# The final norm's gain, kept as columns and spread by products of ones with scaled identities at the opening of each group

## The diff under test

The gain is laid out on the host as columns: partition p of column c holds entry 128 c + p. It is loaded once, at the end of the queue's work in the phase of expert rows alone, into a small buffer that is kept for the rest of the kernel. At each opening ScalarE writes eight diagonal 128x128 matrices, the identity scaled by one column each, into the first 1,024 columns of the buffer `work`, ahead of its squares. TensorE then multiplies a 128x128 matrix of ones with each of the eight, into the same two banks as before. The load of the row at each opening is gone, and with it the row's place in `affine`.

```diff
@@ peer_stage, sync @@
                     sp.dma_start(keys[:, :, :], ...).then_inc(keys_loaded, 16)
+                sp.dma_start(m.final_columns[:, :], A["final_columns"]).then_inc(m.final_loaded, 16)
@@ group_stage @@
-        affine, ones = sb("affine", [FINAL_AT + 1, D]), sb("ones", [FINAL_AT + 1, P])
+        affine, ones = sb("affine", [SHIFT_AT + 1, D]), sb("ones", [P, P])
...
+        final_diag = work.rearrange("p a e c -> p (a e c)")[:, 0:D]
@@ group_stage, sync @@
-                sp.dma_start(affine[FINAL_AT:FINAL_AT + 1, :], A["final_g"].unsqueeze(0)).then_inc(final_loaded, 16)
                 for n in range(2):
                     load_block(n)
@@ group_stage, tensor @@
                 pe.wait_ge(ones_ready, 1)
-                pe.wait_ge(final_loaded, 16)
-                spread(FINAL_AT, GAIN_BANK).then_inc(affine_ready, 1)
+                pe.wait_ge(final_ready, KC)
+                for c in range(KC):
+                    made = nc.tensor.matmul(ps[:, GAIN_BANK + c // 4, c % 4 * P:(c % 4 + 1) * P], ones[:, :], final_diag[:, c * P:(c + 1) * P],
+                                            start=True, stop=True)
+                made.then_inc(affine_ready, 1)
@@ group_stage, scalar @@
                 nc.scalar.preload_act_table_set("natural_log_exp_and_others")
+                act.wait_ge(m.final_loaded, 16)
+                for c in range(KC):
+                    nc.scalar.activation(final_diag[:, c * P:(c + 1) * P], m.ident[:, :], ACT.Copy, scale=m.final_columns[:, c:c + 1]).then_inc(final_ready, 1)
                 for n, t in enumerate(tiles):
                     made = nc.scalar.activation(mix[:, n, :], m.x[:, t, :], ACT.Square, accum_out=inv[:, n:n + 1])
@@ persistent @@
+    m.final_columns, m.final_loaded = sb("final_columns", [P, KC]), nc.alloc_semaphore("final_loaded")
@@ laid_out @@
+    named["final_columns"] = named.pop("final_g").reshape(KC, P).T
```

More of the change, by code:

```diff
@@ L1857 @@
 STICK, SPARSE = 0, 1
-GAIN_AT, SHIFT_AT, FINAL_AT = 0, 32, 64
+GAIN_AT, SHIFT_AT = 0, 32
 FIRST_COL = {STICK: {"q": QA, "k": KA, "g": GA, "v": VA}, SPARSE: {"q": QB, "k": KB, "g": GB, "v": VB}}
@@ L2051, in group_stage @@
         gate_step, gate_ready, gated = sem("gate_step"), sem("gate_ready"), sem("gated")
-        ones_ready, final_loaded, affine_ready = sem("ones_ready"), sem("final_loaded"), sem("affine_ready")
+        ones_ready, final_ready, affine_ready = sem("ones_ready"), sem("final_ready"), sem("affine_ready")
+        final_diag = work.rearrange("p a e c -> p (a e c)")[:, 0:D]
         added, var_ready, inv_step, inv_ready, scaled, normed = sem("added"), sem("var_ready"), sem("inv_step"), sem("inv_ready"), sem("scaled"), sem("normed")
```

## The computation

```python
def rmsnorm(x, g, eps=1e-6):
    x32 = x.astype(jnp.float32)
    y = x32 * lax.rsqrt(jnp.mean(x32 * x32, axis=-1, keepdims=True) + eps)
    return (y * g.astype(jnp.float32)).astype(x.dtype)

def first_block(x, mem, ..., final_g):
    for l in range(DEPTH):
        ...
        hf = rmsnorm(x, norm_ffn_g[l])
        x = x + peer_ffn(hf, w_pq[l], sub_keys[l], peer_u[l], peer_v[l])
    return rmsnorm(x, final_g)

def second_block(x, ...):
    h = x
    for layer in range(DEPTH_2):
        h = hybrid_layer(h, ...)   # ends in layer_norm(ALPHA * x + y, ln_g, ln_b)
    return h
```

## Where the time went without the edit

| | |
|---|---|
| median of 3 runs | 2926.8 us |
| these runs | 2915.02, 2926.8, 2928.5 us |
| the profiled execution | 2910.94 us, span 2909.2 us |
| granted TensorE clock, mean of the span | 0.899 |
| busy share | TensorE 83%, VectorE 60%, ScalarE 31%, GpSimd 43% |
| openings of the three groups | at 1607, 2129 and 2597 us |

### Its profile

The page is one execution under the profiler, slowest core; times in us unless marked ns, Lnnn a source line. Parts: engine busy times, 40 slices in busy tenths (PEclk is TensorE's granted clock), DMA queues, the critical chain, the costliest instruction groups (busy, mean ns, idle before and its releaser), DMA issues. The chain is left out here.

```text
span 2909.2 us, 30949 instructions
## 1 busy us (share of the span) xinstructions
PE 2414.1 (83%) x9839; PEld 1608.1 (55%) x9839; DVE 1745.2 (60%) x3659; ACT 903.1 (31%) x1736; POOL 1254.6 (43%) x947
## 2 busy tenths in 40 slices
PE   6997999968985988988888897799747565669897
PEld 4776878856763444433333575466435444446665
DVE  3444220013224998888895776977788798865151
ACT  3443222233322222222221344244334323323232
POOL 2321554433322234343436646665655776710000
PEclk9998999988997999999989898799778777869998
DMA  4321332232128899999999999999989999974643
GB/s 160 101 69 42 96 109 87 58 130 87 43 82 321 317 367 415 415 418 395 390 418 411 406 405 391 354 407 358 358 331 408 407 407 409 408 278 169 225 173 143
DMA packets 292060, 797.80 MB, mean 274 GB/s; under 512 B 22237, under 2 KB 143733, under 8 KB 259157
## 3 DMA queue, kind: packets, MB, share of 16 engines
q0 software_dynamic: 110592, 536.92, 46.3%
q1 hardware_dynamic: 181333, 259.25, 25.4%
HBM read 787.26 MB, written 14.07 MB: 275 GB/s over the span
## 5 line engine op out<-in xcount | busy, mean ns | idle before, releaser
L1355 POOL DMA_INDIRECT gathered<-in_peer_u,experts x256 | 321.7, 1257 | 217.2 <-DVE group_dots L2664 148.7
L1716 PE MATMUL peer_banks<-gathered,peer_diags 128*128 128x512 f32 x720 | 341.3, 630 | 50.9 <-ACT peer_diags L1771 50.8
L78 PE MATMUL group_banks<-group_x_t,group_ring 128*128 128x128 f32 (+1 forms) x2016 | 337.0, 330 | 20.4 <-ACT group_key_i L2504 8.1
L2680 DVE SCALAR_TENSOR_TENSOR x_res<-gathered,group_weights,x_res 128x1024 f32<-128x1024 f32 x256 | 330.5, 1291 | 10.4 <-DMA gathered<-in_peer_v,experts 5.1
L1353 POOL DMA_INDIRECT gathered<-in_peer_v,experts x256 | 288.6, 1127 | 109.7 <-issue 74.7
L78 PEld LDWEIGHTS group_banks<-group_x_t,group_ring 128*128 128x128 f32 x2016 | 304.0, 206 | 50.9 <-ACT group_x_t L2489 8.4
L2664 DVE CUSTOM_DVE_ANT_0 gathered<-gathered,late_nat 128x1024 f32<-128x1024 f32 x256 | 312.2, 1222 | 8.9 <-DMA gathered<-in_peer_u,experts 7.0
L1337 POOL DMA_INDIRECT gathered<-in_peer_rows,experts x180 | 195.8, 1088 | 271.0 <-PE peer_banks L1716 240.5
L1716 PEld LDWEIGHTS peer_banks<-gathered,peer_diags 128*128 128x128 f32 x720 | 143.6, 203 | 238.2 <-issue 238.2
L1811 DVE CUSTOM_DVE_ANT_0 peer_product<-gathered,early_nat 128x1024 f32<-128x1024 f32 x180 | 214.7, 1222 | 40.6 <-DMA gathered<-in_peer_rows,experts 40.5
L2299 PE MATMUL group_banks<-group_ring,group_x_t 128*128 128x512 f32 x512 | 227.5, 599 | 0.5 <-DMA group_ring<-in_weights 0.5
(11 more groups left out here) (381 smaller groups left out, 4395.8 us busy)
## 6 DMA issues: line engine op xcount, KB each, us to landing
group_ring<-in_weights SPq DMA_DIRECT2D x270, 512.0 KB, 8.3
mixer_wq<-in_w_in SPq DMA_DIRECT2D x24, 512.0 KB, 4.2
mixer_wk<-in_w_in SPq DMA_DIRECT2D x24, 512.0 KB, 5.5
peer_w<-in_w_pq SPq DMA_DIRECT2D x8, 1024.0 KB, 17.2
diff_wv<-in_w_in SPq DMA_DIRECT2D x8, 512.0 KB, 4.1
conv_wb<-in_w_in SPq DMA_DIRECT2D x8, 512.0 KB, 4.1
merge_w<-in_w_conv_out SPq DMA_DIRECT2D x8, 512.0 KB, 4.0
merge_w<-in_w_attn_out SPq DMA_DIRECT2D x8, 512.0 KB, 3.9
```

What stands on the lines that cost most here:

```text
L78: last = nc.tensor.matmul(out, lhsT, rhs, start=n == 0, stop=n == len(pairs) - 1)
L1355: nc.gpsimd.indirect_dma_start(m.gathered[:, slot, 0:D], None, A["peer_u"], bass.IndirectOffsetOnAxis(ap=at, axis=0)).then_inc(m.u_loaded[ ...
L1716: last = nc.tensor.matmul(ps[:, ACC[unit % 2] + half, :], diags[:, r % DIAGS, :], row_buffer(m, r)[:, D + half * BANK:D + (half + 1) * BAN ...
L2680: nc.vector.scalar_tensor_tensor(out=m.x[:, t, :], in0=row_buffer(m, r)[:, D:2 * D], scalar=weights[:, lot % bg.RING, n % bg.LOT:n % bg.LO ...
```

## Forecast, written ahead of the run

The prediction took VectorE's scaling of x, waiting for the spread gain at the group openings, as what counts: 2.4 us later at the last less 0.4 at the first, about 2 us slower, giving 2928 us, range 2914 to 2940.

## On the chip

The edit saved 0.57% of the run time.

The change made the kernel faster: median 2902.21 us (2896.53 to 2910.48, 8 runs) against 2917.03 us (2915.02 to 2928.5, 8 runs), a ratio of 0.9943 with a 95% interval of 0.9925 to 0.996. That is about 15 us less, where 2 us more had been forecast from the three runs known then (median 2926.8 us). The changed kernel was timed again later, beside the experiments, and there the ratio was 0.9983 (0.997 to 0.9995), about 5 us.

A forecast was written before the change was run, and what follows sets the result against it.

The forecast's parts named there:

- the openings alone: At the three group openings: later and earlier starts of VectorE's scaling sum to about 2 us slower, 0.07%.
- 2.4 us more at the last: Last group's opening: TensorE waits for ScalarE's table load and eight diagonals, so VectorE's scaling begins about 2.4 us later.
- 0.4 less at the first: First group's opening: the row landed late, ScalarE's diagonals come sooner, so the scaling begins perhaps 0.4 us earlier.
- nothing else was moved but a small load and every buffer behind the new columns: Outside the openings: only a small load early on and the later buffers move; no time was added for either.
- The rival named in the prediction: Openings and gathers: earlier first start and weights issued first save a few us each, to about 2918 us; no separate chance.
- VectorE in the second: Second group's opening: VectorE waited only 0.50 us, for the inverse root, the gain long spread, so nothing changes.

## Review

### Why the prediction was wrong

**The main cause is an address.** The change adds 32 bytes per partition ahead of all later SBUF buffers. That moves the buffers that the expert rows are gathered into from 224 past a multiple of 256 onto one. An unused buffer of 32 bytes in the old kernel did the same and nothing else, and made it 11 us faster (2909.79 against 2921.33 us, ratio 0.9962, 0.9946 to 0.9978); the full change moved 32 bytes further lost the gain (2924.77 us, ratio 1.002). Put back on the old addresses, as counted from a multiple of 256, with 224 unused bytes, the change took 2928.46 us, and without them 2915.22 on the same chip. The new place, byte 37376, is a multiple of 512 as well; whether 256 or 512 is what counts was not tested. Why the chip moves rows faster to such a place is not shown either.

**Where it was won.** From the first gather of expert rows to the first opening the gathers set the pace: the DMA engines were busy 0.97 of 729.5 us, and the stretch shortened when the gathers got faster and the engines' work stayed as it was. With the buffers on multiples of 256 the gathers' ceiling rose from 421 to 427 GB/s, the share of their 8,192-byte packets that took 309 ns or less rose from 30% (51% at 128 past) to between 94% and 96%, and the stretch fell to between 716 and 722 us in the three executions seen there; in the four seen 32, 128 or 224 past a multiple it was between 726.8 and 729.5. Moving the main buffer of gathered rows alone, with everything else at its old place, gave 722.7 us and a ratio of 0.9978. VectorE's products on those rows stayed at 1.22 us and TensorE's at 592 ns (medians), so it is the writing of the rows that got faster and not the reading by the engines. The same place won nothing in the groups behind. There the rate rose too, from about 408 to about 418 GB/s in most slices between 2140 and 2560 us, and the DMA engines were busy for nearly the whole time either way; yet from the first opening to the last it took 987 to 997 us with the buffers past a multiple and 985 to 1001 with the main buffer on one, four executions each.

**The step that failed.** The prediction added up the openings alone, 2.4 us more at the last and 0.4 less at the first, and then said that nothing else was moved but a small load and every buffer behind the new columns. The thing that decided the time, the move of every buffer, stands in that sentence and was put at nothing; it measured 11 us less. Moving the destination of a stream that keeps the DMA engines busy 0.97 of 700 us needed a price before it could be left out: 1% of that stretch is 7 us, three times what the openings were reckoned at. The two addresses follow from adding up the buffers that are allocated ahead; the price of a place past a multiple of 256 stood in no row of the old kernel's trace, and it took the run with the unused buffer to find it. A smaller part of the miss is the start: 2928 us was reckoned from a median of three runs, 2926.8 us, and eight runs of the same kernel gave 2917.03.

**The rival named in the prediction** had the gathers run ahead because the first opening starts earlier and the weights are issued first. The gathers did run faster, but before that opening, and with the old openings too. It gave 2918 us for another reason; that a second timing of the change gave 2915.22 us, near it, is luck.

**The openings** were sized roughly right by the stretches they were read from. VectorE's scaling in the last opening was forecast 2.4 us later and came 2.3 later, counted from the opening's table load; in the first it was forecast 0.4 earlier and came 0.9 earlier, since the products took 3.36 us there and not 3.75; VectorE in the second still waited about half a microsecond, for the inverse root (0.51 in the change at the old addresses, 0.50 before). By the time of the whole kernel the openings alone cost 6.7 us (ratio 1.0023, 1.0011 to 1.0034), more than the stretches show. What the rest of it is stays open. One candidate was seen and not tied to the change: how soon TensorE returns from its lower clock (granted 0.50, 1.2 GHz) to its upper (1.00, 2.4 GHz) behind the last opening, which made the same products 9.24 us in one execution of the changed kernel and 13.02 in another, and was late in three of four executions with the old spread as with the new. From the last opening to the end the profiles took 312 to 320 us with the old spread and 313 to 322 with the new, a scatter wider than what is to be explained.

**The size.** The two effects together, about 11 us won by the address (6 to 16 by its interval) and 6.7 lost at the openings (3 to 10), fit the 5 us that a second timing of the change measured (2915.22 against 2920.64 us, ratio 0.9983). The first timing, 2902.21 us, 0.9943 or 15 us, is about 10 us more than the second, and that is only in part accounted for: its profiled execution gained 13 us in the gathers against 8 in the second timing's, and its last group was 8.5 us shorter than the second's (312.8 against 321.3 us), some 4 of them by the early return of the clock. The kernel before had as short a last group in its profile (312.1 us), so nothing ties it to the change. The first timing's runs had a mean granted clock of 0.899 to 0.907, those of the second timing 0.894 to 0.903. Why that was so is not shown.

**What the Trainium skill says of it.** The Trainium skill, on its page "DMA: Bandwidth & Descriptors" in the section "How a descriptor splits into AXI transactions", says that descriptors are cut at addresses that are multiples of 256 bytes, and that one which starts elsewhere pays for the bytes back to the boundary below. The runs fit a unit of 256 in so far as 128 past one did not bring the gain (420 to 423 GB/s in most full slices, 421 at 224 past); they do not tell 256 from 512. They do not agree with a cost that grows with the distance: an estimate by the Trainium skill's account for rows of 8,192 bytes is 224 extra bytes, 2.7%, at the old place and 32 extra bytes, 0.4%, in the run moved 32 bytes on, and those two stretches took 729.5 and 728.7 us, with 30% and 31% of the packets at 309 ns or less. The Trainium skill's account is of reads, and here the moved side is the one written. Whether the side that is read follows that account was not tested here.

### What to carry to other kernels

Where gathers of long rows into SBUF set the pace of a stretch, look up the byte at which the destination starts in its partition, and try it on a multiple of 512 (the only places seen to gain; a multiple of 256 may do); a small buffer allocated early moves everything behind it, and here gave 11 us of 2921, 0.4%, that had nothing to do with its use. Before a difference of that size is credited to a change, run the old kernel with an unused buffer of the same size in the same place. When a change moves every buffer, price that by the time in which the DMA engines set the pace, and not as nothing; that they are busy is not enough, since the groups here had them as busy and gained nothing.

### What had not been expected of the hardware

Gathers of 8,192-byte rows into SBUF ran at 427 to 428 GB/s in their best slices of 15 us where the destination started on a multiple of 256 bytes (and of 512), and mostly at 419 to 423, with single slices up to 425, where it started 32, 128 or 224 past one. The distances 32 and 224 cost the same (728.7 us against 729.5 and 728.5 for the stretch), and 128 nearly so (726.8). TensorE was back at its upper clock (granted 1.00) ten microseconds after the last opening in one execution of the changed kernel, and still at 0.50 after twenty in another.
